# A hybrid decoder layer on eight cores: another order of work in the first slots

### Which function is being tuned?

```python
def reference(x, norm_w, w_in, ret_norm_w, q_norm_w, k_norm_w, sinks, rel_bias, w_out):
    h = rms_norm(x, norm_w)                       # x: (8, 2048, 1024)
    rq, rk, rv, rg, sq, sk, sv, sg = jnp.split(h @ w_in, offsets, axis=-1)
    # widths:  256  256  512  512  512  128  128  512   (2816 in all)
    ro = retention(rotary(rq), rotary(rk), rv)    # 4 heads, chunks of 128 rows, a state carried on
    ro = group_norm_per_head(ro) * ret_norm_w * silu(rg)
    so = sliding_window_attention(sq, sk, sv, q_norm_w, k_norm_w, sinks, rel_bias)
                                                  # 8 heads on 2 kv heads, window 128, q and k RMS-normed
    so = so * silu(sg)
    return x + jnp.concatenate([ro, so], -1) @ w_out
```

### Which lines change?

In SyncE's program the rope table of tile 5 is loaded before the transpose of x 5 and the output weights, and not after them; and in slot 0 the loads of x 7, rope 6 and the second read of x 1 stand at the end of the slot, behind its four transposes. TensorE's V projections of tiles 0 to 3 are cut in chunks 0-5 and 6-7. ScalarE makes the statistics of x 6 after the gates of slot 0. VectorE updates the state before its sums for tile 4 and scales q and k of tile 4 before the statistics of slot 0; its casts of the first half of the output weights move from slot 1 to the end of slot 0. GpSimd scales x 6 after it has made the gated results of slot 0, and casts the second half of the output weights at the end of slot 0 and not in slot 1.

```diff
@@ -356,6 +356,14 @@
                 if t >= 4:
                     sp.wait_ge(v_rot, t - 3)
                 sp.dma_start(out=rt[t % 4][:, :], in_=rope_d[t * 128:(t + 1) * 128, :]).then_inc(drt[t % 4], 16)
+
+            def load_next(t):
+                if t + 7 < NT:
+                    load_x(t + 7)
+                if t + 6 < NT:
+                    load_rot(t + 6)
+                if t + 1 < NT:
+                    load_xr(t + 1)
 
             def load_piece(n):
                 matrix, c0, cols, first, chunks = PIECES[n]
@@ -430,22 +438,18 @@
             load_w(0, C_RG)
             load_rot(4)
             load_w(0, C_SG)
+            load_rot(5)
             turn_x(LEAD + 1)
             load_w(1, 0)
             load_x(6)
             load_w(1, 512)
             load_xr(0)
-            load_rot(5)
             for t in range(NT):
                 f = t + LEAD
                 if 0 < t <= TAIL:
                     turn_swa(t - 1)
-                if t + 7 < NT:
-                    load_x(t + 7)
-                if t + 6 < NT:
-                    load_rot(t + 6)
-                if t + 1 < NT:
-                    load_xr(t + 1)
+                if t > 0:
+                    load_next(t)
                 if f < NT:
                     turn_qk(f)
                 if f + 2 < NT:
@@ -460,6 +464,8 @@
                     turn_qn(f)
                 if t > 0:
                     store(t - 1, 1)
+                else:
+                    load_next(t)
             store(NT - 1, 0)
             store(NT - 1, 1)
             for i in range(2 * NXR):
@@ -748,14 +754,14 @@
                 proj_skv(f)
 
             pe.wait_ge(a_qkT, LEAD)
-            project_tiles([0, 1], P_V, C_V, 512, range(0, 4), p_v)
+            project_tiles([0, 1], P_V, C_V, 512, range(0, 6), p_v)
             transpose_qn(0)
             pe.wait_ge(v_qn, 2)
-            project_tiles([2, 3], P_V, C_V, 512, range(0, 4), p_v)
+            project_tiles([2, 3], P_V, C_V, 512, range(0, 6), p_v)
             transpose_qn(1)
-            project_tiles([0, 1, 2, 3], P_V, C_V, 512, range(4, 6), p_v)
+            project_tiles([0, 1], P_V, C_V, 512, range(6, 8), p_v)
             transpose_qn(2)
-            project_tiles([0, 1, 2, 3], P_V, C_V, 512, range(6, 8), p_v)
+            project_tiles([2, 3], P_V, C_V, 512, range(6, 8), p_v)
             transpose_qn(3)
             for t in range(TAIL):
                 f = t + LEAD
@@ -994,7 +1000,6 @@
                     copy_sv(f)
                 if t == 0:
                     qk_norm(f)
-                    norm_stat(f + 2)
                 if t >= TAIL:
                     gate_ret(t)
                     gate_swa(t)
@@ -1008,6 +1013,8 @@
                 if t < TAIL:
                     gate_ret(t)
                     gate_swa(t)
+                if t == 0:
+                    norm_stat(f + 2)
                 if t == TAIL - 1:
                     act.activation(warm[:, :], eps5[:, :], AF.Exp)
             for half in range(2):
@@ -1212,9 +1219,9 @@
             sum_k(0)
             sum_k(1)
             cast(v_[1])
+            cast(v_[2])
             scale_qk(0)
             scale_qk(1)
-            cast(v_[2])
             sum_k(2)
             sum_k(3)
             cast(v_[3])
@@ -1228,17 +1235,15 @@
                     rotate(f)
                 mask_ret(t)
                 if t == 1:
-                    for n in pieces_of(1, 0) + pieces_of(1, 512):
+                    for n in pieces_of(1, 512):
                         cast(n)
-                if t == 0:
-                    sum_q(f)
                 if t + 1 < NT:
                     update_state(t)
                 if t == 0:
+                    sum_q(f)
                     sum_k(f)
+                    scale_qk(f)
                 stats(t)
-                if t == 0:
-                    scale_qk(f)
                 if 0 < t < TAIL:
                     sum_q(f)
                     sum_k(f)
@@ -1256,6 +1261,9 @@
                     normalize(t)
                 mix_swa(t, 0)
                 mix_swa(t, 1)
+                if t == 0:
+                    for n in pieces_of(1, 0):
+                        cast(n)
                 if TAIL <= t < NT - 1:
                     normalize(t)
                 if t + 1 == NT:
@@ -1362,10 +1370,10 @@
                     mix_ret(t - 1)
                 if t > 0:
                     weigh_scores(t, 1)
-                if f + 2 < NT:
+                if t > 0 and f + 2 < NT:
                     scale_x(f + 2)
-                if t < 2:
-                    for n in pieces_of(1, 512 * t):
+                if t == 0:
+                    for n in pieces_of(1, 0):
                         cast(n)
                 if 0 < t < TAIL:
                     mix_ret(t)
@@ -1373,6 +1381,9 @@
                 gate_den(t, 1)
                 if t == 0:
                     mix_ret(t)
+                    scale_x(f + 2)
+                    for n in pieces_of(1, 512):
+                        cast(n)
             mix_ret(NT - 1)
 
         with nc.Block() as block:
```

### What did one profiled run look like?

How to read it: one execution, slowest core, us unless ns; L and a number is a source line. 1 busy time by engine, 2 the same in 40 slices (tenths; PEclk the granted TensorE clock), 3 DMA queues, 4 the chain that set the end, 5 groups by cost and what they waited for, 6 DMA issues and landing times.

```text
span 298.5 us, 7118 instructions; the slowest of 8 cores (295.1 to 298.5 us)
## 1 busy us (share of the span) xinstructions
PE 266.7 (89%) x1752; PEld 130.3 (44%) x1752; DVE 179.5 (60%) x547; ACT 195.1 (65%) x380; POOL 175.8 (59%) x195
## 2 busy tenths in 40 slices
PE   0688988966679999999999999999999999798995
PEld 0634454432233544545453535354545454344442
DVE  0436687352395484848484848575757576657661
ACT  2963576637544867777776868585866659687641
POOL 2026843863683757575757575756665557668750
PEclk9999999997897999999999999999999999999999
DMA  6999999999997966979497958595643444344423
GB/s 171 259 315 300 300 288 323 268 255 222 242 194 224 216 183 121 238 104 256 99 208 155 211 140 241 123 225 130 158 113 107 124 93 113 92 148 134 124 68 128
DMA packets 62983, 55.30 MB, mean 185 GB/s; under 512 B 44288, under 2 KB 46432, under 8 KB 62944
## 3 DMA queue, kind: packets, MB, share of 16 engines
q1 hardware_dynamic: 61888, 53.80, 71.3%
q0 software_dynamic: 1056, 1.05, 2.5%
HBM read 37.14 MB, written 8.39 MB: 153 GB/s over the span
## 4 chain that ended last, share of the span: by engine, by line
PE 58%; SPq 22%; DMA 5%; POOL 5%; issue 4%; ACT 3%; DVE 1%; DVEq 0%; ACTq 0%; POOLq 0%
PE p_b L485 33%; PE p_b L708 17%; SPq L367 10%; DMA s_ys<-w_in 5%; POOL s_Pbf L1301 3%; SPq L383 3%; SPq L389 3%; PE p_b L579 3%; SPq L358 2%; SPq L342 2%; PE p_b L663 1%; SPq L402 1%; PE p_b L666 1%; DMA s_mT<-s_mixed 1%; PE p_b L647 1%
## 5 line engine op out<-in xcount | busy, mean ns | idle before, releaser
L485 PE MATMUL p_b<-s_w_in_bf,s_xT 128*128 128x512 bf16 (+1 forms) x680 | 148.1, 365 | 5.9 <-DVE s_t L1040 2.8
L485 PEld LDWEIGHTS p_b<-s_w_in_bf,s_xT 128*128 128x128 bf16 x680 | 62.2, 98 | 67.0 <-issue 16.3
L708 PE MATMUL p_b<-s_w_out_bf,s_mT 128*128 128x512 bf16 x256 | 59.7, 387 | 2.3 <-DMA s_mT<-s_mixed 2.3
L1301 POOL TENSOR_TENSOR s_Pbf<-s_Pff,s_EBc 128x512 bf16<-128x512 f32 x32 | 39.9, 1268 | 22.4 <-ACT s_Pff L910 22.3
L1310 POOL TENSOR_TENSOR s_mixed<-s_ys,s_gates 128x512 bf16<-128x512 f32 x16 | 20.3, 1269 | 42.0 <-ACT s_gates L890 40.1
L910 ACT ACTIVATE s_Pff<-p_b,s_mtmp 128x512 f32<-128x512 f32 x54 | 35.4, 686 | 11.6 <-POOL s_Pbf L1301 11.1
L708 PEld LDWEIGHTS p_b<-s_w_out_bf,s_mT 128*128 128x128 bf16 x256 | 25.0, 99 | 33.8 <-issue 6.2
L1145 DVE TENSOR_TENSOR s_xr<-p_b,s_xr 128x512 f32<-128x512 f32 x32 | 22.0, 689 | 13.2 <-PE p_b L708 12.6
L1078 DVE TENSOR_TENSOR s_sT<-p_b,s_par 128x256 bf16<-128x256 f32 x32 | 12.1, 419 | 29.2 <-PE p_b L615 29.2
L910 ACT ACT_TABLE_LOAD x11 | 14.1, 1283 | 23.1 <-PE p_b L579 23.1
L1301 POOL TENSOR_TENSOR s_Pbf<-s_Pff,s_EBp 128x512 bf16<-128x512 f32 x22 | 27.8, 1286 | 0.0
(11 more groups left out here) (117 smaller groups left out, 384.1 us busy)
## 6 DMA issues: line engine op xcount, KB each, us to landing
s_xs<-x SPq DMA_DIRECT2D x16, 512.0 KB, 6.3
s_xr<-x SPq DMA_DIRECT2D x16, 512.0 KB, 5.2
out<-s_xr SPq DMA_DIRECT2D x32, 256.0 KB, 2.4
s_st<-w_in SPq DMA_DIRECT2D x8, 512.0 KB, 14.7
s_rt<-rope SPq DMA_DIRECT2D x16, 256.0 KB, 6.4
s_xr<-w_in SPq DMA_DIRECT2D x6, 512.0 KB, 14.9
s_w_out_bf<-w_in SPq DMA_DIRECT2D x4, 512.0 KB, 13.2
s_st<-w_out SPq DMA_DIRECT2D x4, 512.0 KB, 10.1
```

Source lines behind the costliest of these rows:

```text
L485: ins = pe.matmul(out[:, 0:n], xT[t % NXT][:, c, :], w_in_bf[:, c, c0:c0 + n], start=c == 0, stop=c == 7)
L708: ins = pe.matmul(b_out(t)[hf][:, :], mT[t % 2][:, c, :], w_out_bf[:, c, hf * 512:(hf + 1) * 512], start=first and c == chunks[0], stop=la ...
L1301: pool.tensor_tensor(Pbf[2 * g + which][:, :], p_buffer(t, which, g), EB[:, g * 4:(g + 1) * 4, :].rearrange("p h i -> p (h i)"), ALU.mult) ...
```

### What were the times without the change?

| stretch, us | what runs there | TensorE busy, us | granted clock | DMA share |
|---|---|---|---|---|
| 45 to 60 | V projections of the first four tiles, start of slot 0 | 14.30 of 15 | 1.00 | 1.14 |
| 60 to 75 | end of slot 0, start of slot 1 | 9.50 of 15 | 0.82 | 0.96 |
| 75 to 90 | slot 1 | 9.97 of 15 | 0.95 | 1.05 |
| 90 to 105 | end of slot 1, slot 2 | 14.96 of 15 | 0.89 | 0.95 |
| 105 to 120, 120 to 135, 135 to 150 | later slots | 15.00 of 15 each | 1.00 | 0.65, 0.87, 0.72 |

### What was expected?

It took TensorE to set the end, its early waits going back to transfers: 6.8 us removed plus about 1, of which some 4 of 7.8 remain, the clock perhaps adding 1; predicted 294.5 us, range 291.3 to 297.2 us.

### Did it help?

The kernel now needs 0.85% more time.

The changed kernel took 300.43 us (median of three runs, 300.29 to 300.84) against 298.5 us before; the ratio is 1.0085, with a 95% interval of 1.0048 to 1.0121. It is slower by 0.85%, clear of the noise. In this and all later sets, executions in which one die of the chip ran slow count in the medians and not in the ratios.

The account below looks back on a forecast made before the run.

Parts of the forecast that it names:

- TensorE sets the end, and slots 0 and 1 decide: TensorE is busy without a break in later slots, so slots 0 and 1's loss or gain to about 95 us reaches the end.
- The early waits go: TensorE's waits in slots 0 and 1: about 1.3 + 2.7 + 2.8 = 6.8 us removed, about 1 us more before slot 0's attention.
- x 7 lands near 86 us: The load of x 7, now behind four transposes, lands later, near 86 us; its statistics had begun at 82.38 us.
- The output product's last part starts near 87 us: Waiting for a transpose behind the moved loads, this part, which had started at 90.04 us, was put near 87 us.
- Of the 7.8 us saved in slots 0 and 1, some 4 remain: Late x 7 and the output product's late transpose take back part of the 7.8 us; some 4 us are kept.
- A clock held up by shorter gaps may add 1 us: Eight projection matmuls took 3.48 us before and 1.89 us later, so shorter TensorE gaps may add 1 us of gain.
- The base: The starting time the saving was taken off: the timed 298.5 us, while the rows came from an execution of 300.02 us.
- The way to the other side: x 7 after 92 us, and 300 us: Strongest way to a slower kernel: x 7 lands after 92 us, ScalarE holds tile 5 back, 300 us; slower by over 0.2%: 0.08.

### Why was the prediction wrong?

The prediction was 294.5 us, faster; the measured time is 300.43 us, slower by 0.85%.

**The main cause.** The change put three loads (x 7, rope 6, x 1 again, 1.25 MB) behind the four transposes of slot 0 in SyncE's queue, and so made two things late at once: x 7, for which ScalarE stood 7.54 us, and the transposed attention half of the first output product, issued right behind the loads, for which TensorE stood 5.81 us. Each of the two by itself holds TensorE up to about the same time. On the slowest core of one execution each, slot 2 started at 94.69 us with both late, at 94.37 with only x 7 late, at 94.97 with only the attention half late, and at 88.88 with neither. So mending one brings nothing: with x 7 alone early the kernel took 300.53 us, with the attention half alone ahead of the loads 302.91 us, and with both 295.06 us, 1.13% faster than the kernel before.

Putting all three loads back ahead of the transposes is no cure: with that the kernel took 299.29 us, still 0.52% above the kernel before. There x 7 is in time, but the transpose of x 6 takes 7.77 us (2.58 in the changed kernel), the other half of the product's operand is issued at 81.78 us (76.48), and TensorE stands 3.33 us for it. Why this is slower than the kernel before, and not equal to it, stays open.

Point by point:

- *TensorE sets the end, and slots 0 and 1 decide.* Right. From its first projection of slot 2 to the end the slowest core took 203.3 to 204.1 us in seven of the eight profiled executions, of the kernel before, the changed one and its variants; the eighth (206.8 us) is told below.
- *The early waits go.* Right in part. The waits for tile 4's q (1.79 us), for the normalised tile (2.69) and for rope 5's result (2.78) became 0.66, 1.77 and nothing: 4.8 us in place of the 6.8 expected. Two new waits of 1.22 and 1.54 us were not foreseen, the second for exponentials held up by GpSimd's early casts. TensorE still reached the state matmuls of slot 1 at 77.45 us in place of 83.30: the attention of slot 0 began 1 us earlier, as expected, and two groups of eight projections that had taken 3.48 and 3.45 us took 1.89 each.
- *x 7 lands near 86 us.* Right: its statistics began at 86.26 us.
- *The output product's last part starts near 87 us.* Too early for the slowest core: it started at 88.82 us. On the eight cores of that execution it started between 85.27 and 89.69 us.
- *Of the 7.8 us saved in slots 0 and 1, some 4 remain.* This is the step that failed. The prediction had worked out two late arrivals and then took a part off a sum of waits, as if what was saved ahead of them still counted; the new wait of 5.81 us stood nowhere in its sum. What remains is only the difference of the landings: by its own figures 90.04 - 87 = 3 us, by the measured ones 90.04 - 88.82 = 1.2 us. That an earlier TensorE gains nothing here was measured: with GpSimd's casts put back in slot 1 the wait for the exponentials went, TensorE waited 8.1 us for the two halves of the operand in place of 6.9, and the kernel took 301.54 us.
- *A clock held up by shorter gaps may add 1 us.* The clock did rise early (0.82 to 1.00 from 60 to 75 us), and the two groups of projections gained 3.2 us by it, but ahead of the landing. Behind it the sign was wrong: one long gap took the place of several short ones, the granted clock of 75 to 90 us fell from 0.95 to 0.81, that of 90 to 105 us from 0.89 to 0.85, and the 12 matmuls behind the gap took 5.28 us (4.44 before). With the attention's small matmuls behind them, also slower, that used up the 1.2 us: slot 2 started at 94.69 us, before at 94.80.
- *The base.* The rows came from an execution of 300.02 us, and the sum was taken off the timed 298.5 us. The two profiled executions differ by 0.27 us, the timed medians by 1.93: the one before lay 1.52 us above its median, the one after 0.14 below. No faster execution of the kernel before was profiled, so where its rows would differ is not known.
- *The way to the other side: x 7 after 92 us, and 300 us.* The time was met by luck. x 7 did not come after 92 us but at 86.26, and with x 7 early the time stayed at 300.53 us, because the attention half was late beside it.

Why mending the attention half alone (302.91 us) is 2 us slower than mending nothing is settled in part. On its slowest core slot 2 starts no earlier (94.37 us, 94.69 in the changed kernel), and from there to the end takes 206.8 us in place of 204.1. TensorE's wait of 5.11 us now stands right ahead of slot 2, whose first eight projections take 3.48 us and not 1.89, and slot 2 as a whole 16.88 us and not 15.29; another 1.1 us is lost near the end, where the clock is 0.96 from 260 to 280 us (1.00 in the changed kernel). Why the clock falls there was not tested.

### What carries over to other kernels?

When loads are moved behind urgent transfers in one queue, list everything that is issued behind them too, and the first use of each; the next urgent transfer in line is hit as well as the moved load's own consumer. Look also at where the queue stands idle: here it stood 8.6 us for one operand with the loads behind it. Where two arrivals end a wait at about the same time, repair them together before judging either: here each alone measured as no gain or a loss, and the pair as 5.7 us. And a gain ahead of a transfer's landing counts only down to that landing.

### What did the runs show of the hardware?

On the slowest cores a transpose of 128 x 512 bf16 by DMA was in use 6.9 us after its issue with 1.25 MB of loads issued just ahead of it in the same queue, 6.0 us with 0.75 MB, and at most 2.5 us with none. Over the eight cores it was 5.1 to 7.7 us with 1.25 MB and 4.2 to 6.3 us with 0.75 MB; with none it was 2.6 to 3.0 us on the four cores where TensorE stood waiting for it. The Trainium skill, page "DMA: Bandwidth & Descriptors", section "Queues, rings and completion order", says that SyncE's transfers run on one ring for each DMA engine and that descriptors are consumed there in ring order; the three figures agree with that. No run here tells it from transfers that share the engines' bandwidth.

The issue of a transpose took longer with loads just ahead of it: that of x 6 held SyncE's queue for 7.7 to 8.8 us on the eight cores of the kernel before, and for 1.3 to 4.2 us in the changed kernel, where the three loads come later; with them put back ahead and the rest of the change kept it was 3.7 to 7.8 us.

TensorE's granted clock fell to the lower of its two levels in slot 1. On core 3 of the changed kernel it was 0.50 (1.2 GHz) from 86 to 94 us, through and behind the wait of 5.81 us, and 12 matmuls of the output product took 5.28 us. The length of the last wait alone does not tell it: on core 0 of the same execution the same 12 took 4.44 us behind a wait of 3.40 us, on core 2 they took 2.75 us at 1.00 (2.4 GHz) behind one of 3.84 us. Core 2 had its low clock earlier, 0.50 from 78 to 84 us, behind a wait of 4.00 us for the exponentials, and 16 matmuls that took 2.76 us on core 3 took 4.81 there. With the attention half transposed ahead of the loads and x 7 loaded early, no wait of the slowest core in slots 0 and 1 was over 3.3 us and its clock stayed at 1.00 from 60 us on.

The eight cores run the same program on other data, and their spans differed by up to 6 us in one execution of the changed kernel (292.9 to 298.9 us). The metric is the slowest core, so a change that helps only some cores does not show: the fastest cores of the changed kernel, at 292.9 to 293.7 us, were about as fast as those of the kernel before (292.0 to 293.8 us), while the slowest were slower by 2.4 us between the medians (298.8 to 299.3 against 295.6 to 297.1).
